# Router turns and logits moved inside the last output products of a hybrid encoder kernel

## The diff under test

The turns of the third quarter and the logits of the second and third quarters and of the last quarter's first tile, which stood after the last output product, are issued inside the second tile of that product. After it remain the turns and logits of the last quarter's second tile. The four output products take banks 1, 0, 1, 0 (second tile of the last: 1) in place of 0, 1, 0, 1 (0), and the wait for the last reader of bank 0 moves from the first product to the second. The rounding of the last quarter, and its remainder on GpSimd, is done for one tile at a time; the first tile's part comes ahead of the second tile's squares.

```diff
--- before.py
+++ after.py
@@ -722,9 +722,11 @@
                         m = xh[:, 512 * i:512 * i + 512]
                         nc.gpsimd.tensor_tensor(m, m, pre[:, n % 2, :], ALU.add).then_inc(S["mix_p"], 1)
                     if kind == "out":
-                        pool.wait_ge(S["h_hi_s"], l * 4 + n + 1)
-                        nc.gpsimd.tensor_tensor(quarter(xh_parts[1], n), quarter_rows(n),
-                                                quarter(xh_parts[0], n).bitcast(F32), ALU.subtract).then_inc(S["h_lo_p"], 1)
+                        for i, tiles in enumerate((slice(0, TT),) if n < 3 else (slice(0, 1), slice(1, TT))):
+                            pool.wait_ge(S["h_hi_s"], l * 5 + n + i + 1)
+                            nc.gpsimd.tensor_tensor(quarter(xh_parts[1], n)[:, tiles], quarter_rows(n)[:, tiles],
+                                                    quarter(xh_parts[0], n)[:, tiles].bitcast(F32),
+                                                    ALU.subtract).then_inc(S["h_lo_p"], 1)
 
 
 
@@ -747,6 +749,28 @@
 
                 i = SLOT_OF[n]
                 pe.wait_ge(landed[i], (l * USES[i] + NTH[n] + 1) * 16)
+
+            def turn_h(l, n):
+
+                pe.wait_ge(S["h_v"], l * 4 + n + 1)
+                for c in (2 * n, 2 * n + 1):
+                    for tt in range(TT):
+                        at = (c % 2) * T + tt * P
+                        last = pe.transpose(bank[2 + n][:, at:at + P], h3[:, tt, c * P:c * P + P], ident)
+                last.then_inc(S["turned_h"], 1)
+
+            def logit(l, n, tiles=range(TT)):
+
+                for tt in tiles:
+                    if n == 3:
+                        pe.wait_ge(S["hT_in_v"], l * TT + tt + 1)
+                    elif tt == 0:
+                        pe.wait_ge(S["hT_in_s"], l * 3 + n + 1)
+                    for k in (2 * n, 2 * n + 1):
+                        last = pe.matmul(bank[6 + tt][:, 0:20], hT_at(n)[:, (k % 2) * T + tt * P:(k % 2) * T + tt * P + P],
+                                         wr[:, k * 20:k * 20 + 20], start=(k == 0), stop=(k == KD - 1))
+                if n == 3 and 1 in tiles:
+                    last.then_inc(S["logit_pe"], 1)
 
             def turn_last(l, tt):
 
@@ -1011,19 +1035,23 @@
                         last.then_inc(S["branch_pe"], 1)
                     elif kind == "out":
                         u = N_UNITS + n
+                        if n == 0:
+                            pe.wait_ge(S["unit_s"], l * N_UNITS + N_UNITS)
                         if n == 1:
-                            pe.wait_ge(S["unit_s"], l * N_UNITS + N_UNITS)
+                            pe.wait_ge(S["mix_v"], l * 12 + 12)
                         if n >= 2:
                             pe.wait_ge(S["h_v"], l * 4 + n - 1)
                         for tt in range(TT):
-                            o = bank[n % 2][:, tt * 256:tt * 256 + 256]
+                            o = bank[(n + 1) % 2][:, tt * 256:tt * 256 + 256]
                             if n == 3 and tt == 1:
                                 last.then_inc(S["out_first"], 1)
                                 pe.wait_ge(S["h_v"], l * 4 + 3)
-                                o = bank[0][:, 0:256]
+                                o = bank[1][:, 0:256]
+                                turn_h(l, 2)
                             for half in range(2):
                                 if n == 3 and tt == 1 and half == 1:
                                     turn_last(l, 0)
+                                    logit(l, 1)
                                 w_h, w_l = part_of(w_hi, u, half), part_of(w_lo, u, half)
                                 if tt == 0:
                                     pe.wait_ge(S["hi_s"], l * (2 * N_SPLIT) + 2 * u + half + 1)
@@ -1031,37 +1059,26 @@
                                     if n == 0 and tt == 0 and k % 2 == 0:
 
                                         pe.wait_ge(S["m_lo_v"], l * 4 + k // 2 + 1)
-                                        pe.wait_ge(S["mix_v"], l * 12 + 12)
                                     for m in (m_hi3, m_lo3):
                                         pe.matmul(o, m[:, k, tt * P:tt * P + P], w_h[:, k - 4 * half, :],
                                                   start=(k == 0 and m is m_hi3), stop=False)
                                 if tt == 0:
                                     pe.wait_ge(S["lo_v"], l * (2 * N_SPLIT) + 2 * u + half + 1)
+                                if n == 3 and tt == 1 and half == 1:
+                                    logit(l, 2)
+                                    logit(l, 3, (0,))
                                 for k in range(4 * half, 4 * half + 4):
                                     last = pe.matmul(o, m_hi3[:, k, tt * P:tt * P + P], w_l[:, k - 4 * half, :],
                                                      start=False, stop=(k == KD - 1))
                         last.then_inc(S["out_pe"], 1)
                     elif kind == "turn_h" and n == 3:
                         turn_last(l, 1)
...
+                    elif kind == "turn_h" and n < 2:
+                        turn_h(l, n)
+                    elif kind == "logit" and n == 0:
+                        logit(l, 0)
+                    elif kind == "logit" and n == 3:
+                        logit(l, 3, (1,))
 
 
 
@@ -1084,7 +1101,7 @@
                         free(step)
                     if step == 0:
                         if free is None:
-                            pe.wait_ge(S["h_lo_p"], l * 4 + 4)
+                            pe.wait_ge(S["h_lo_p"], l * 5 + 5)
                     for c in (2 * step, 2 * step + 1):
                         for part in range(2):
                             for tt in range(TT):
@@ -1359,9 +1376,10 @@
                 split_hi(1, 0, l)
                 split_hi(1, 1, l)
 
-                def rows_hi(n):
-
-                    nc.scalar.activation(quarter(xh_parts[0], n), quarter_rows(n), ACT.Copy).then_inc(S["h_hi_s"], 1)
+                def rows_hi(n, tiles=slice(0, TT)):
+
+                    nc.scalar.activation(quarter(xh_parts[0], n)[:, tiles], quarter_rows(n)[:, tiles],
+                                         ACT.Copy).then_inc(S["h_hi_s"], 1)
 
                 def part_squares(n):
 
@@ -1373,6 +1391,7 @@
                         act.wait_ge(S["sq2"], l * 4 + n)
                     for tt in range(TT):
                         if n == 3 and tt == 1:
+                            rows_hi(3, slice(0, 1))
                             act.wait_ge(S["h_v"], l * 4 + 4)
                         at = tt * D + 256 * n
                         last = nc.scalar.activation(zone_s[:, 512 + T * tt:512 + T * tt + T], h[:, at:at + 256], ACT.Square,
@@ -1517,7 +1536,7 @@
                 part_squares(3)
                 act.wait_ge(S["ss_v"], l + 1)
                 nc.scalar.activation(std, ss, ACT.Sqrt, bias=eps1, scale=1.0 / D).then_inc(S["std_s"], 1)
-                rows_hi(3)
+                rows_hi(3, slice(1, TT))
                 act.wait_ge(S["rd_v"], l * 2 + 1)
                 nc.scalar.activation(g4b, g4a, ACT.Exp).then_inc(S["rexp_s"], 1)
                 act.wait_ge(S["rd_v"], l * 2 + 2)
@@ -1800,14 +1819,14 @@
                                 else:
                                     dve.wait_ge(S["out_pe"], l * 4 + 4)
                                 hs = h3[:, tt, 256 * n:256 * n + 256]
-                                V.scalar_tensor_tensor(hs, bank[0 if tt else 1][:, 0:256], 0.5, hs, ALU.mult,
+                                V.scalar_tensor_tensor(hs, bank[tt][:, 0:256], 0.5, hs, ALU.mult,
                                                        ALU.add).then_inc(S["h_v"] if tt else S["h_first"], 1)
                                 if tt == 0:
                                     turned_last(0)
                             continue
                         dve.wait_ge(S["out_pe"], l * 4 + n + 1)
                         hs = h3[:, :, 256 * n:256 * n + 256]
-                        V.scalar_tensor_tensor(hs, bank[n % 2][:, :].rearrange("p (t d) -> p t d", t=TT), 0.5, hs,
+                        V.scalar_tensor_tensor(hs, bank[(n + 1) % 2][:, :].rearrange("p (t d) -> p t d", t=TT), 0.5, hs,
                                                ALU.mult, ALU.add).then_inc(S["h_v"], 1)
 
 ```

## What the kernel has to compute

```python
h = x                                             # (1, 256, 1024) float32
for l in range(DEPTH):                            # DEPTH = 2
    h = h + hybrid_mixer(rmsnorm(h, norm_mix[l]), w_in[l], ...)   # ends with: return merged @ w_o
    h = h + hierarchical_moe(rmsnorm(h, norm_ffn[l]), ...)
return rmsnorm(h, norm_final)

def hierarchical_moe(xn, wg, bg, we, be, w1, w3, w2):
    ...
    g_logits = (xf @ wg).astype(jnp.float32) + bg.astype(jnp.float32)      # 4 groups
    g_sel = jnp.argmax(g_logits, axis=-1)
    ...
    e_logits = ((xf @ we).astype(jnp.float32) + be.astype(jnp.float32)).reshape(N, N_GROUPS, EXPERTS_PER_GROUP)
    ...
    top_v, top_i = lax.top_k(e_logits, TOP_K)                              # 2 of the 4 experts of the group
    top_w = jax.nn.softmax(top_v, axis=-1) * g_gate
    ...
    for e in range(N_EXPERTS):                                             # 16
        h = jax.nn.silu(xf @ w1[e]) * (xf @ w3[e])
        out = out + combine[:, e:e + 1] * (h @ w2[e])
```

## Where the time went without the edit

| what | value |
|---|---|
| median time of 3 | 1105.62 us |
| the profiled execution's own time | 1104.57 us |
| its span, instructions | 1102.8 us, 17942 |
| TensorE busy | 1065.4 us (97%) |
| VectorE busy | 560.9 us (51%) |
| ScalarE busy | 372.5 us (34%) |
| GpSimd busy | 118.4 us (11%) |
| the chain that ended last | TensorE 83%, VectorE 8%, ScalarE 5%, issue 3%, DMA 1% |

### One profiled run, no edit

One profiled execution on the slowest core, in us unless ns is written; L12 is line 12 of the kernel. 1 busy time (PEld: TensorE's weight loads), 2 busy tenths in 40 slices (PEclk: granted clock), 3 DMA queues, 4 the chain that ended last, 5 costly groups with the idle time before them and its releaser, 6 DMA issues.

```text
span 1102.8 us, 17942 instructions
## 1 busy us (share of the span) xinstructions
PE 1065.4 (97%) x7207; PEld 785.7 (71%) x7219; DVE 560.9 (51%) x1014; ACT 372.5 (34%) x745; POOL 118.4 (11%) x101
## 2 busy tenths in 40 slices
PE   6999999999999999999989999999999899999997
PEld 6988889999974545454569888899999745454543
DVE  4486876444555333333365868764445453233333
ACT  5475653323431111111164656533234311111112
POOL 2232330010010000000022323300100100000000
PEclk9999999999999999999999999999999999999999
DMA  9884432537678999999877444325376779999992
GB/s 308 274 308 153 153 136 94 192 115 267 263 311 339 428 427 427 426 427 427 342 231 236 166 153 153 128 102 191 115 263 260 317 306 429 427 427 428 426 429 84
DMA packets 71107, 305.70 MB, mean 277 GB/s; under 512 B 4272, under 2 KB 22800, under 8 KB 58288
## 3 DMA queue, kind: packets, MB, share of 16 engines
q1 hardware_dynamic: 69568, 302.85, 70.2%
q0 software_dynamic: 880, 0.63, 0.4%
q10 hardware_dynamic: 576, 1.05, 0.3%
HBM read 303.86 MB, written 3.04 MB: 278 GB/s over the span
## 4 chain that ended last, share of the span: by engine, by line
PE 83%; DVE 8%; ACT 5%; issue 3%; DMA 1%; DVEq 0%; SPq 0%; ACTq 0%
PE bank L830 29%; PE bank L1124 11%; PE bank L1195 10%; PE bank L1144 10%; PE bank L1009 6%; PE bank L1091 3%; DVE w_lo L1636 2%; PE bank L1213 2%; PE bank L1036 1%; ACT w_hi L1331 1%; PE bank L1215 1%; DVE sm L1725 1%; PE bank L900 1%; PE bank L934 1%; ACT zone_p L1460 1%
## 5 line engine op out<-in xcount | busy, mean ns | idle before, releaser
L1636 DVE TENSOR_TENSOR w_lo<-ring,w_hi 128x1024 fp32r<-128x1024 f32 x148 | 190.4, 1301 | 167.2 <-ACT w_hi L1331 166.8
L830 PE MATMUL bank<-xn_hi,w_hi 128*128 128x256 f32 x832 | 210.3, 290 | 0.5 <-DVE xn_lo L1657 0.4
L1331 ACT ACTIVATE w_hi<-ring 128x1024 fp32r<-128x1024 f32 x148 | 154.6, 1057 | 159.4 <-PE bank L830 140.4
L830 PE MATMUL bank<-xn_lo,w_hi 128*128 128x256 f32 x832 | 204.3, 283 | 0.0
L830 PEld LDWEIGHTS bank<-xn_hi,w_hi 128*128 128x128 f32 x832 | 159.0, 191 | 6.2 <-issue 3.6
L830 PEld LDWEIGHTS bank<-xn_lo,w_hi 128*128 128x128 f32 x832 | 159.2, 191 | 0.2
L830 PE MATMUL bank<-xn_hi,w_lo 128*128 128x256 f32 x832 | 116.8, 283 | 0.6 <-DVE w_lo L1636 0.6
L830 PEld LDWEIGHTS bank<-xn_hi,w_lo 128*128 128x128 f32 x832 | 107.3, 192 | 0.8 <-DVE w_lo L1636 0.8
L1939 DVE SCALAR_TENSOR_TENSOR y_lo<-bank,sm,y_hi 128x512 fp32r<-128x512 f32 x34 | 25.5, 751 | 101.7 <-ACT y_hi L1556 101.7
L1195 PE MATMUL bank<-ring,zone_t 128*64 128x512 f32 x320 | 70.9, 595 | 0.0
L1542 ACT ACTIVATE zone_t<-bank 128x256 f32<-128x256 f32 x16 | 6.1, 383 | 150.5 <-PE bank L1162 150.5
(11 more groups left out here) (297 smaller groups left out, 1886.4 us busy)
## 6 DMA issues: line engine op xcount, KB each, us to landing
ring<-in_w SPq DMA_DIRECT2D x56, 2048.0 KB, 19.7
early<-in_w SPq DMA_DIRECT2D x32, 2048.0 KB, 17.3
ring<-in_w_in SPq DMA_DIRECT2D x31, 2048.0 KB, 8.7
tenth<-in_w SPq DMA_DIRECT2D x11, 2048.0 KB, 15.6
ring<-in_w_o SPq DMA_DIRECT2D x8, 1024.0 KB, 8.6
ring<-in_w_in SPq DMA_DIRECT2D x4, 1024.0 KB, 6.7
ring<-in_w_pa SPq DMA_DIRECT2D x2, 2048.0 KB, 7.8
ring<-in_w_pb SPq DMA_DIRECT2D x2, 2048.0 KB, 8.4
```

Source lines behind the costliest of these rows:

```text
L830: last = pe.matmul(o, lhs, rhs, start=(first and k == ks[0] and w is w_h and x_ is xn_hi3), stop=(done and low == 1 and k == ks[-1]))
L1331: nc.scalar.activation(part_of(w_hi, n, half), weights_of(n, half), ACT.Copy).then_inc(S["hi_s"], 1)
L1636: V.tensor_tensor(part_of(w_lo, n, half), weights_of(n, half), part_of(w_hi, n, half).bitcast(F32), ALU.subtract).then_inc(S["lo_v"], 1)
```

## Measured

New time over old: 1.0022, so close to no change.

| | before | changed |
|---|---|---|
| median of 16 runs | 1105.26 us | 1107.6 us |
| lowest to highest | 1103.01 to 1107.81 | 1105.64 to 1109.8 |
| ratio, 95% interval | | 1.0022 [1.0014, 1.0029] |
| profiled execution: time, span | 1104.57, 1102.8 us | 1106.77, 1104.9 us |

The kernel became slower by about 2.4 us (0.0022 of 1105.26), and the interval of the ratio lies wholly above 1. Three lines of the page of the changed kernel: the span, the busy times, and the chain that ended last by engine.

The account below looks back on a forecast made before the run. TensorE bounds the kernel up to the last output product, then one chain of waits to the gather. Per layer +2.5 - 0.5 - 0.5 - 0.9 = +0.6 us, +1.2 us in all: 1106.9 us, range 1105.3 to 1109.2.

Parts of the forecast that it names:

- The moved work is paid in full: Up to the last output product's end: 24 moved turn and logit instructions, 0.10 us each, delay it 2.5 us a layer.
- Half a microsecond back at the last turn, another half at the logits: Behind the last output product: last turn starts earlier, 0.5 us back; four logit instructions and a small wait, another 0.5 us.
- The subtraction freed from GpSimd: Router's chain: GpSimd's last part, halved by tiles, ends before VectorE's 1.08 us subtraction starts, 0.9 us back a layer.
- The other bank brings nothing.: First output product: starts about 2 us earlier, but its end stays put, waiting for VectorE's second subtraction; no gain.
- The fillers outlast the chain: Ahead of the ranking: 18 fillers at clock 0.50 outlast the router's chain by about 3 us in both layers, 1112.8 us.

## Afterwards

### Why the prediction was right in its range and wrong in two of its steps

The forecast was no clear change, leaning slower: 1106.9 us, range 1105.3 to 1109.2. The kernel took 1107.6 us, 1.0022 [1.0014, 1.0029] of before: inside the range, but just past the 0.2% that the forecast gave a chance of 0.66 to stay within, and so in the outcome that it gave 0.23. The main cause is the step that the forecast priced highest: TensorE issues without a gap up to the end of the last output product, and 24 turn and logit instructions that had stood behind that end, mostly beside a wait for VectorE, now stand ahead of it. The end came 2.65 us later in each layer, and 1.1 us of that came back behind it. With the moved work alone put back, the rest of the change kept, the kernel took 1103.42 us, 0.9992 [0.9983, 1.0001] of before, so that the move costs some 3.3 us. The other PSUM bank is a second, smaller cause, and the rounding of the last quarter by tiles is a gain that hides part of both.

- **The moved work is paid in full.** Forecast 2.5 us a layer, from 0.10 us an instruction; measured 2.65 us (from the first quarter's add to the last tile's, 16.96 us before and 19.61 us after in layer 1). Right.
- **Half a microsecond back at the last turn, another half at the logits.** Forecast 1.0 us, measured 1.11 and 1.06 us: from the last tile's add to the router's first operation it took 3.28 us before and 2.17 and 2.22 us after. Right.
- **The subtraction freed from GpSimd.** Forecast 0.9 us back, since GpSimd's last part, halved, should end before VectorE's subtraction starts; measured 0.6 us. VectorE is held up by GpSimd, as the forecast said, but the step missed on where the two meet. GpSimd's half was shorter, 0.84 us in place of 1.51 us, yet it began 0.24 us behind the router's first operation, where the whole had begun 0.16 us behind it, so that it still met the subtraction, which took 0.49 us and not the 0.17 us that it takes when it is free. That it is GpSimd was shown by rounding the last quarter whole in the changed kernel: its 1.51 us operation then met the next pair of VectorE, which took 1.66 us in place of 0.34 us. By the Trainium skill, page "SBUF — State Buffer", section "SBUF: two separate sides", GpSimd and a VectorE operation with two SBUF inputs share a port pair that one of them holds for its whole instruction; the trace agrees, 1.66 us against 0.34 us.
- **"The other bank brings nothing."** This step failed. It is true of the path: with the clock at full level VectorE's add of the first quarter came when it did, 9.01 us after the mixer's last sum against 9.02 us. But TensorE now stood idle for 1.95 us in the middle of the first product, where it had stood idle for 1.85 us ahead of it, and in layer 0 the clock fell to the 1.2 GHz level behind that. The kernel before with the other bank alone took 1106.08 us, 1.0019 [1.0010, 1.0028] of the 1104.20 us beside it; in its trace both openings (the starts of the output products) ran at a granted clock of 0.50, and the time from the mixer's last sum to the gather was 1.48 us longer in each layer. In the changed kernel, putting the banks back took the ratio from 1.0022 to 1.0009 [1.0000, 1.0018], some 1.4 us, though the two intervals overlap. The forecast had looked at clock falls only for the fillers.
- **The fillers outlast the chain.** This was the forecast's way to a clear loss, 3 us a layer. It came in small: the fillers of both layers began at the slow level, and the ranking's first product waited for them, which cost 0.28 and 0.38 us. With 14 fillers in place of 18 this wait was gone and layer 1 0.38 us shorter. The forecast had all 18 at the slow pace; the fall ended within them, and of the 17 that the trace shows 9 and 10 ran at full speed.

The sum was half of what the path gave. By the path alone a layer comes to +1.33 us (2.65 - 1.06 - 0.62 + 0.38, with rounding), 2.6 us in all, where the forecast had 1.2 us; the largest parts missing were the subtraction's 0.3 us and the ranking's wait of 0.3 to 0.4 us. The range was wide enough to hold it. Nor do the measured 2.4 us prove that sum to the last tenth: each fall on useful work moves an execution by 1.3 to 1.5 us, the kernel before has them too, on layer 1's gather in its trace, and the changed one has them in the opening instead. That these two nearly cancel is luck and no part of the forecast.

**What stays open.** Of the openings in the traces, 6 of 10 with the new bank ran slow, and 1 of 6 with the old one. Sixteen are too few to say that the new order loses the clock more often there, and the length of the idle time doesn't sort them: it was 1.95 us in all ten of the former, and among the latter the four behind 1.85 us kept the full clock while one of the two behind 1.76 us lost it. For the other bank alone the granted clock of all executions says more. On average it was 0.9956, and 0.9954 in the kernel before beside it; of those at 0.997, the two with the other bank took 1105.08 and 1105.37 us and the nine of the kernel before 1102.60 to 1104.10 us. So the bank alone loses no more clock, but loses it where it costs more. The traces fit this: the kernel before fell once on fillers, which cost nothing, and once on the gather, and the other fell in both openings, at 1.5 us each. That the executions without a trace did the same isn't shown. Nor is it settled why the bank costs 2.1 us alone, about 1.4 us within the change, and nothing that shows in the median beside the rounding by tiles (0.9992 against 0.9991); the intervals of these ratios are about 0.0009 to either side.

### What to carry to other kernels

Work that fills the waits behind a product costs little there (here 1.1 us of its 2.65 us a layer); moved ahead of it, into a stretch where TensorE has no gap, each instruction delays everything that follows, and only what it truly stood in the way of comes back. An earlier start that runs into the same last operand gained nothing here, and moved a fall of the clock from fillers, where it cost nothing, onto products. What did help was the smallest part, halving an operation of GpSimd so that it meets less of VectorE's serial chain: alone it took 0.58 us out of each layer's path, and the kernel took 0.9991 [0.9982, 1.0000] of before.

### What the runs showed of the hardware

- After an idle time of 1.95 us of TensorE, with products without a gap ahead of it and behind it, the granted clock went to 0.50 in six of ten cases, 0.1 to 1.5 us after the restart. Behind 1.85 us ahead of the same products it stayed at 1.00 in four of four, and behind 1.76 us it fell in one of two. Each such fall cost 1.3 to 1.5 us in the output products. It differs from layer to layer in the same execution: of the changed kernel only layer 0's opening fell. It differs between executions of one kernel as well: 29 of the kernel before had mean granted clocks from 0.992 to 0.998, the nine fastest 0.997 and the nine slowest 0.992 to 0.996. By the Trainium skill, page "TensorE: Matmul & The Clock Gate", section "What's actually happening", the number of slow products at a kernel's start varies from run to run of the same kernel. These executions agree in kind, with 0.992 to 0.998 over a whole execution; they don't tell where in it the clock was low.
- A filler sequence has two effects on a chain that runs beside it: begun at the slow level, 18 of them (5.4 us for the 17 that the trace shows) outlast a chain of 5 us by 0.3 to 0.4 us; begun at full speed, the 17 take 3.8 us, end early and leave TensorE idle (1.27 us with the moved work put back, 2.24 us with the rounding whole). The gather's first products ran slow behind the 2.24 us, and behind 1.72 us in layer 1 of the kernel before; behind 1.73 and 1.84 us, with the other bank alone, they did not.
- How long VectorE is held up depends on where GpSimd's operation stands: the same subtraction took 1.08 us beside a whole operation of 1.51 us, 0.49 us beside a half of 0.84 us, and 0.17 us when it started 0.08 us ahead of the whole one, which then held up the next pair.
